# Latent attention as one list of steps, with two heads' rotary queries in one tile

**Profiler page.** One profiled execution on the slowest core, in us unless ns is written; L12 is line 12 of the kernel. 1 busy time (PEld: TensorE's weight loads), 2 busy tenths in 40 slices (PEclk: granted clock), 3 DMA queues, 4 the chain that ended last, 5 costly groups with the idle time before them and its releaser, 6 DMA issues.

```text
span 4001.0 us, 59542 instructions; the slowest of 8 cores (3990.7 to 4001.0 us)
## 1 busy us (share of the span) xinstructions
PE 3796.5 (95%) x20528; PEld 1821.7 (46%) x20528; DVE 2014.2 (50%) x2846; ACT 1682.5 (42%) x2553; POOL 352.4 (9%) x814
## 2 busy tenths in 40 slices
PE   6999999999979898999999999899999798989999
PEld 2444444444435454444444444344444354544444
DVE  3444446445366655535435444553544656555352
ACT  3444453223357675313234444432233576733130
POOL 1111110000000000000111111100000000000000
PEclk9999999999999999999999999999999899999999
DMA  6221224354410012456542212243443100033643
GB/s 154 48 48 38 48 43 69 61 90 65 86 38 23 22 22 36 67 118 125 97 112 48 59 38 43 43 78 65 85 76 63 38 22 22 17 53 61 133 70 86
DMA packets 90240, 251.16 MB, mean 63 GB/s; under 512 B 8288, under 2 KB 8672, under 8 KB 89952
## 3 DMA queue, kind: packets, MB, share of 16 engines
q0 software_dynamic: 56736, 183.79, 27.2%
q1 hardware_dynamic: 33216, 63.57, 4.9%
HBM read 414.31 MB, written 16.78 MB: 108 GB/s over the span
## 4 chain that ended last, share of the span: by engine, by line
PE 88%; DVE 5%; ACT 3%; issue 2%; DMA 1%; POOL 0%; ACTq 0%; DVEq 0%; SPq 0%; POOLq 0%
PE psum L497 15%; PE psum L512 15%; PE psum L490 15%; PE psum L657 10%; PE psum L644 5%; PE psum L729 5%; PE psum L1196 3%; PE psum L1149 3%; PE psum L1175 3%; PE psum L1177 2%; PE psum L1124 2%; PE psum L693 1%; DVE hT L471 1%; PE psum L707 1%; PE psum L1060 1%
## 5 line engine op out<-in xcount | busy, mean ns | idle before, releaser
L490 PE MATMUL psum<-hT,ring 128*128 128x512 bf16 x2816 | 641.6, 379 | 9.7 <-DVE hT L471 7.3
L497 PE MATMUL psum<-hT,ring 128*128 128x512 bf16 x2816 | 639.3, 380 | 0.0
L512 PE MATMUL psum<-f_u,ring 128*128 128x512 bf16 x2816 | 611.4, 379 | 0.0
L657 PE MATMUL psum<-ring,hT 128*128 128x512 bf16 x2048 | 482.1, 380 | 4.5 <-DMA ring<-wts 4.5
L1682 POOL DMA_DIRECT2D ring<-wts x394 | 213.5, 544 | 2851.9 <-PE psum L497 1137.9
L1402 ACT ACTIVATE m_P<-psum,m_rk 128x512 bf16<-128x512 f32 (+3 forms) x640 | 374.6, 620 | 151.3 <-PE psum L1180 86.1
L490 PEld LDWEIGHTS psum<-hT,ring 128*128 128x128 bf16 x2816 | 275.4, 98 | 347.7 <-issue 19.6
L497 PEld LDWEIGHTS psum<-hT,ring 128*128 128x128 bf16 x2816 | 276.2, 98 | 334.2 <-issue 4.1
L512 PEld LDWEIGHTS psum<-f_u,ring 128*128 128x128 bf16 x2816 | 275.3, 98 | 331.8
L544 ACT ACTIVATE f_s<-f_c 128x1024 f32<-128x1024 f32 x176 | 186.0, 1057 | 513.6 <-DVE f_c L581 513.6
L539 ACT ACTIVATE f_c<-psum,prm_s 128x1024 f32<-128x1024 f32 x176 | 211.9, 1204 | 400.8 <-PE psum L490 400.8
(11 more groups left out here) (131 smaller groups left out, 4009.9 us busy)
## 6 DMA issues: line engine op xcount, KB each, us to landing
ring<-wts POOLq DMA_DIRECT2D x258, 512.0 KB, 5.2
ring<-wts POOLq DMA_DIRECT2D x128, 352.0 KB, 4.6
xT<-xin SPq DMA_DIRECT2D x32, 512.0 KB, 17.7
r_cs<-rrope SPq DMA_DIRECT2D x32, 512.0 KB, 4.1
xout<-xT SPq DMA_DIRECT2D x32, 512.0 KB, 4.7
m_rope<-mrope SPq DMA_DIRECT2D x24, 512.0 KB, 4.1
ring<-wts POOLq DMA_DIRECT2D x8, 288.0 KB, 4.9
rmask_s<-rmask SPq DMA_DIRECT2D x1, 256.0 KB, 13.1
```

The lines of the kernel that those rows point to most:

```text
L490: mm = te.matmul(psum[:, g0 + tt, :], w[:, c, 128:256], hT[:, T * 2 + tt, c, :], start=c == 0, stop=c == 7)
L497: mm = te.matmul(psum[:, g0 + 2 + tt, :], w[:, c, 0:128], hT[:, T * 2 + tt, c, :], start=c == 0, stop=c == 7)
L512: mm = te.matmul(psum[:, b, :], wo[kk // 11][:, kk % 11, :], f_u[:, kk, tt * 512:(tt + 1) * 512], start=kk == 0, stop=kk == NF - 1)
L657: mm = te.matmul(psum[:, b, :], hT[:, it, c, blk * 128:(blk + 1) * 128], ret_w[(which, 'ab'[c // 4])][:, c % 4, :], start=c == 0, stop=c == 7)
```

**Starting point.**

- time before, 3 runs: 4138.14 us median, 4004.11 to 4241.33 us
- the profiled execution: 4002.22 us
- its span, core 1 (slowest; the cores 3990.7 to 4001.0): 4001.0 us
- granted TensorE clock, mean of the cores: 0.985 to 0.987
- PE busy: 3796.5 us (95%)
- DVE, ACT, POOL busy: 2014.2, 1682.5, 352.4 us
- shares of the chain that ended last: PE 88%, DVE 5%, ACT 3%, issue 2%, DMA 1%

**Task.**

```python
c_q, c_kv, k_rope = split(rms_norm(x) @ w_in, [384, 640])        # D_MODEL 1024, SEQ 2048
q = (rms_norm(c_q) @ w_qb).reshape(B, S, 8, 192)                 # 128 plain columns + 64 rotary ones
kv = (rms_norm(c_kv) @ w_kvb).reshape(B, S, 8, 256)
k_nope, v = kv[..., :128], kv[..., 128:]
k = concatenate([k_nope, broadcast(k_rope)])                     # one rotary key for all heads
q, k = rms_norm(q), rms_norm(k)                                  # each head by itself
q[..., 128:], k[..., 128:] = rope(q[..., 128:]), rope(k[..., 128:])
for blk in range(16):                                            # 128 queries, keys up to their end
    p = softmax(where(chunk_mask, q[blk] @ k[:stop].T * 192 ** -0.5, MASK_VALUE))
    o[blk] = p @ v[:stop]
x = x + o @ w_out
x = x + conv_ffn(rms_norm(x))                                    # FFN_DIM 2816
```

**Patch.**

- The two lists of 160 steps become one of 320, G first. The keys and values of the second group are made head by head (`kv_pieces`) among the steps of the last query tile of the first group, for the last head in the first steps of the second group.
- The queries of a pair of heads are begun three pairs ahead (`q_pieces`) and ended two ahead, in buffers of three; those of the first pair are begun in the input stage, those of the next two beside the keys and values of group 0.
- The rotary parts of two heads stand in one tile of 128 rows without zeros (`m_qr`); the rotary keys are kept twice, each copy with zeros in the other head's rows (`m_kr`). For that `m_P` has 3 buffers, not 4, and `m_oT` 1, not 2.
- GpSimd makes the cosine products of the queries and the squares for the two norms ahead of the next channel mixer; both norms now stand among the last steps.
- At the start the weights' loads no longer stand behind the arrival of `gtab`, and VectorE's first work no longer behind `rmask`; SyncE's loads come in another order.

The diff, cut to its core (VectorE's and ScalarE's programs follow the same lists as TensorE's):

```diff
-    m_kr = place("m_kr", [128, S], BF16)
+    m_kr = place("m_kr", [128, 2, S], BF16)
...
-    m_P = place("m_P", [128, 4, 512], BF16)
+    m_P = place("m_P", [128, 3, 512], BF16)
     m_o = place("m_o", [128, 2, 4, 128], BF16)
-    m_oT = place("m_oT", [128, 2, 4, 512], BF16)
-    m_qn = place("m_qn", [128, 2, 2, 512], BF16)
-    m_qr = place("m_qr", [128, 2, 2, 512], BF16)
+    m_oT = place("m_oT", [128, 4, 512], BF16)
+    m_qn = place("m_qn", [128, 3, 2, 512], BF16)
+    m_qr = place("m_qr", [128, 3, 512], BF16)
     m_t = place("m_t", [128, 2, 512], F32)
     m_qfr = place("m_qfr", [128, 512], F32)
...
+                if tt == 2 and fc >= 4:
+                    for part in ((0,), (1, 2))[fc - 4]:
+                        pe_mla_qpart(L, 0, part, n % 8)
+                        n += 1
+                if tt == 3 and fc == 5:
+                    for head in range(2):
+                        pe_mla_qsum(L, 0, head, n % 8)
+                        n += 1
...
-    steps = [(it, hl, jb) for it in range(4) for hl in range(4) for jb in range(4 * it + 4)]
+    steps = [(G, it, hl, jb) for G in range(2) for it in range(4) for hl in range(4) for jb in range(4 * it + 4)]
...
+    def q_pieces(n):
+
+        ph = phase_of(n)
+        i = n - phase_first[ph]
+        length = phase_last[ph] - phase_first[ph] + 1
+        out = []
+        if i == 0 and ph + 2 < 16:
+            out.append((ph + 2, 5))
+        if ph + 3 < 16:
+            out += [(ph + 3, j) for j, eighth in ((0, 1), (1, 2), (2, 3), (3, 5), (4, 6), (6, 7)) if eighth * length // 8 == i]
+        return out
+
...
+    def y_pieces(n):
+
+        G, it, hl, jb = steps[n]
+        r = n - step_no[(G, it, 0, 0)]
+        return [d for d in range(8) if tile_before(G, it) and 3 + d * (4 * it + 2) // 8 == r]
+
+    def kv_pieces(n):
+
+        G, it, hl, jb = steps[n]
+        if (G, it) == (0, 3) and hl > 0:
+            return {3: [(hl - 1, 'k', 0)], 4: [(hl - 1, 'v', 0)], 5: [(hl - 1, 'k', 1), (hl - 1, 's', 0)],
+                    6: [(hl - 1, 'v', 1)], 7: [(hl - 1, 'k', 2), (hl - 1, 's', 1)], 8: [(hl - 1, 'v', 2)],
+                    9: [(hl - 1, 'k', 3), (hl - 1, 's', 2)], 10: [(hl - 1, 'v', 3)], 11: [(hl - 1, 's', 3)]}.get(jb, [])
+        if (G, it) == (1, 0) and hl < 2:
+            return {0: [(3, 'k', 0)], 1: [(3, 'k', 1), (3, 's', 0)], 2: [(3, 'k', 2), (3, 's', 1)],
+                    3: [(3, 'k', 3), (3, 's', 2)], 4: [(3, 's', 3), (3, 'v', 0)], 5: [(3, 'v', 1)], 6: [(3, 'v', 2)],
+                    7: [(3, 'v', 3)]}[hl * 4 + jb]
...
-        te.matmul(psum[:, b, 0:512 - c0], m_kn[:, hl, jb * 128:(jb + 1) * 128], m_qn[:, p, head, c0:512],
+        pe.wait_ge(*sig['dve_qn'].at((L, u, head)))
+        pe.wait_ge(*sig['dve_qr'].at((L, u)))
+        te.matmul(psum[:, b, 0:512 - c0], m_kn[:, hl, jb * 128:(jb + 1) * 128], m_qn[:, u % 3, head, c0:512],
                   start=True, stop=False)
-        mm = te.matmul(psum[:, b, 0:512 - c0], m_kr[:, jb * 128:(jb + 1) * 128], m_qr[:, p, head, c0:512],
+        mm = te.matmul(psum[:, b, 0:512 - c0], m_kr[:, head, jb * 128:(jb + 1) * 128], m_qr[:, u % 3, c0:512],
                        start=False, stop=not diag)
...
+    def pe_mla_kv1(L, hl, kind, tt):
+
+        if (hl, kind, tt) == (0, 'k', 0):
+            mla_w['kv'] = weight('mkv1')
+        b = misc((L, 1, kind, hl, tt))
+        if kind == 'k':
+            pe_mla_k(L, 1, hl, tt, b)
+        elif kind == 's':
+            pe.wait_ge(*sig['act_ksq'].at((L, 1, hl, tt)))
+            for blk in range(4):
+                mm = te.matmul(psum[:, b, blk:blk + 1], sqk(tt)[:, blk * 128:(blk + 1) * 128], ones[:, 0:1],
+                               start=True, stop=True)
+            mm.then_inc(*pe_up('pe_ks', (L, 1, hl, tt)))
+            free[b] = sig['dve_kt'].at((L, 1, hl, tt))
+        else:
+            for blk in range(4):
+                for c in range(2):
+                    mm = te.matmul(psum[:, b, blk * 128:(blk + 1) * 128], m_ckv(tt)[:, c, blk * 128:(blk + 1) * 128],
+                                   mla_w['kv'][:, c, 512 + hl * 128:512 + (hl + 1) * 128], start=c == 0, stop=c == 1)
+            mm.then_inc(*pe_up('pe_v', (L, 1, hl, tt)))
+            free[b] = sig['dve_v'].at((L, 1, hl, tt))
+
+    def pe_mla_v(L, tb):
         b = (16 + tb) % 5
...
+    def first_pieces(i):
+
+        return {0: [(0, 6)], 1: [(0, 5)], 4: [(1, 0)], 6: [(1, 1)], 8: [(1, 2)], 10: [(1, 3)], 12: [(1, 4)], 15: [(1, 6)],
+                18: [(1, 5)], 20: [(2, 0)], 22: [(2, 1)], 24: [(2, 2)], 27: [(2, 3)], 29: [(2, 4)], 31: [(2, 6)]}.get(i, [])
+
...
+        pe_mla_kv0(L)
+        pe_mla_s(L, 0)
+        pe_mla_s(L, 1)
+        for n in range(NS):
+            if n + 2 < NS:
+                pe_mla_s(L, n + 2)
+            pe_mla_pv(L, n)
+            G, it, hl, jb = steps[n]
+            if tr_piece(n):
+                pe_mla_tr(L, *tr_piece(n))
+            for d in y_pieces(n):
+                pe_mla_y(L, *tile_before(G, it), d)
+            for piece in kv_pieces(n):
+                pe_mla_kv1(L, *piece)
+            for u, j in q_pieces(n):
+                pe_mla_qpiece(L, u, j)
+            if steps[n] == (1, 3, 1, 8):
+                pe_norm(L + 1, 0, misc((L, 'norm', 0)), 'pool_sq')
+            if steps[n] == (1, 3, 3, 4):
+                pe_norm(L + 1, 1, misc((L, 'norm', 1)), 'pool_sq')
         pe_mla_tr(L, 1, 3, 3)
         for d in range(8):
             pe_mla_y(L, 1, 3, d)
-        pe_norm(L + 1, 1, 0)
 
     def act_mla_in(L):
         act_squares(L, 2)
...
+        ve.memset(m_kr[64:128, 0, :], 0.0).then_inc(*sig['dve_one'].up((L, 'a')))
+        ve.memset(m_kr[0:64, 1, :], 0.0).then_inc(*sig['dve_one'].up((L, 'b')))
...
-            ve.tensor_tensor(out=m_kr[:, tt * 512:(tt + 1) * 512], in0=m_t[:, 0, :], in1=m_t[:, 1, :], op=ALU.add
-                             ).then_inc(*sig['dve_kr'].up((L, tt)))
+            for head in range(2):
+                rows = slice(64 * head, 64 * head + 64)
+                ve.tensor_tensor(out=m_kr[rows, head, tt * 512:(tt + 1) * 512], in0=m_t[rows, 0, :], in1=m_t[rows, 1, :],
+                                 op=ALU.add).then_inc(*sig['dve_kr'].up((L, tt, head)))
+            sig['dve_kr'].also((L, tt))
...
-        ve.tensor_tensor(out=m_t[:, 0, :], in0=m_xg[:], in1=m_rope[:, j % 2, 0, :], op=ALU.mult
-                         ).then_inc(*sig['dve_t'].up((L,) + u + (0,)))
-        dve.wait_ge(*sig['pe_rot'].at((L,) + u))
+        dve.wait_ge(*sig['pe_rot'].at((L, u)))
         ve.tensor_tensor(out=m_t[:, 1, :], in0=psum[:, misc_bank[(L, u, 'rot')], :], in1=m_rope[:, j % 2, 1, :],
-                         op=ALU.mult).then_inc(*sig['dve_t'].up((L,) + u))
-        dve.wait_ge(*sig['dve_t'].at((L,) + u))
-        for head in range(2):
-            rows = slice(64 * head, 64 * head + 64)
-            ve.tensor_tensor(out=m_qr[rows, p, head, :], in0=m_t[rows, 0, :], in1=m_t[rows, 1, :], op=ALU.add
-                             ).then_inc(*sig['dve_qr'].up((L,) + u + (head,)))
+                         op=ALU.mult).then_inc(*sig['dve_t'].up((L, u)))
+        dve.wait_ge(*sig['dve_t'].at((L, u)))
+        dve.wait_ge(*sig['pool_t'].at((L, u)))
+        if u >= 3:
+            dve.wait_ge(*sig['pe_s'].at((L, phase_last[u - 3])))
+        ve.tensor_tensor(out=m_qr[:, u % 3, :], in0=m_t[:, 0, :], in1=m_t[:, 1, :], op=ALU.add
+                         ).then_inc(*sig['dve_qr'].up((L, u)))
...
+    def pool_mla_t(L, u):
+
+        j = 4 + u // 8 * 4 + u % 8 // 2
+        loads_until(pe_pos[('pe_rot', (L, u))])
+        pool.wait_ge(*sig['in_mrope%d' % (j % 2)].at((L, j)))
+        pool.wait_ge(*sig['dve_xg'].at((L, u, 1)))
+        pool.wait_ge(*sig['dve_qr'].at((L, u - 1)) if u > 0 else sig['dve_kr'].at((L, 3)))
+        po.tensor_tensor(out=m_t[:, 0, :], in0=m_xg[:], in1=m_rope[:, j % 2, 0, :], op=ALU.mult
+                         ).then_inc(*sig['pool_t'].up((L, u)))
+
+    def pool_squares(L, ti):
+
+        loads_until(pe_pos[('pe_s', (L - 1, step_no[(1, 3, 2 * ti, 0)]))])
+        pool.wait_ge(*sig['dve_qn'].at((L - 1, 15, 1)))
+        pool.wait_ge(*norm_sum_done(*norm_before[(L, ti)]))
+        x_ready(pool, L, ti)
+        for c in range(8):
+            x = xT[:, c, ti * 512:(ti + 1) * 512]
+            po.tensor_tensor(out=sq8[:, c, :], in0=x, in1=x, op=ALU.mult).then_inc(*sig['pool_sq'].up((L, ti, c)))
 
 
 
...
-        act_squares(L + 1, 1)
-        act_rstd(L + 1, 1)
...
+        dve.wait_ge(*sig['in_prm'].at('done'))
+        dve_ret_h(0, 0, range(8))
...
-        dve.wait_ge(*sig['in_rmask'].at('done'))
...
+        loads_until(-1)
         pool.wait_ge(*sig['const'].at('half'))
         pool.wait_ge(*sig['in_gtab'].at('done'))
         for s in range(2):
-            pool_ret(4 * s)
+            L = 4 * s
+            pool_ret(L)
+            for u in range(16):
+                pool_mla_t(L + 2, u)
+            pool_squares(L + 3, 0)
+            pool_squares(L + 3, 1)
         loads_until(None)
```

(137 more changed lines are left out.)

397 lines of the change are left out of this document (170 added, 227 removed).

**Forecast.** The prediction took TensorE to bound the kernel, 3796.5 of 4001.0 us busy. Gains of 75 + 10 + 14, about 99 us of 4004, gave 3905 us, 8 times in 10 between 3855 and 3975 us.

**Outcome.** Change in run time: +1.0%.

The changed kernel took 4043.65 and 4043.98 us, the kernel before 4003.26 and 4004.11 us. The ratio is 1.010, with a 95% interval from 1.0057 to 1.0144: slower by 1%, where 2.5% faster was forecast. Core 1's span was 4038.5 us at a clock of 0.989 in the changed kernel, and 4001.0 us at 0.987 before.

The account below looks back on a forecast made before the run.

Parts of the forecast that it names:

- its idle time in short tiles and at the group change: Attention: TensorE waits for the query chain through VectorE, 24.5 us for the normed rotary query and 13.8 us for the rotated.
- 60 to 65% of 125 us of idle time in the two attentions: Both attentions: share of TensorE's idle time to be won by beginning queries three pairs ahead, 38 us each, 75 in all.
- the three short stretches that it names: Attention, where eight short steps hide a query chain, groups change, and at the end: TensorE idle 10.8, 10.6 and 5.1 us.
- its other side: Attention steps: second group's keys and values and GpSimd's products cost 128 us, giving about 4035 us; no separate chance given.
- 99 us of gain: Whole kernel: forecast sum of 75 us idle time, 10 us clock and 14 us at the start, of 4004 us.
- short tiles would become bound by VectorE: Short attention tiles: a pair of short steps costs VectorE about 10 us against some 7 us on TensorE.
- The 10 us from a clock kept up: Attentions: two 30 us stretches at clock 0.8 lose 4 to 6 us each per attention; half comes back.
- The 14 us at the start: Kernel start: weights' loads wait 17.8 us for a small table; with DMA full, 14 us come back, not 18.

**Why the prediction was wrong.**

The main cause of the outcome: the keys and values of the second group of heads were made piece by piece among the steps of attention, through two PSUM banks that they share with queries, sums, transposes and outputs. With them alone put back into a block of their own, through five banks, the kernel took 3996 us, 48 us less than the changed kernel's 4044 us and level with the 4004 us of before. The stretch over the change of groups (the last tile of 512 queries of the first group and the first tile of the second) went from 111.4 to 134.0 us with the change and back to 110.1 us with the block. With the same pieces one to a step in steps 1 to 14 of a head, where they had stood in 9 steps, the kernel took 4032 to 4035 us, 10 us less, and TensorE's waits for the bank of the keys in the last tile of the first group fell from 10.8 to 3.9 us. That the two banks are what these pieces wait for is read from the traces and borne out by this run; no run gave the pieces more banks.

Point by point:

- That TensorE sets the time, and that its idle time in short tiles and at the group change is what can be won, was right as a reading of the kernel before. TensorE still waits for the same thing, 27.5 us for the normed rotary query where it was 24.5 us.
- That 60 to 65% of 125 us of idle time in the two attentions would be won, 75 us, is the step that failed. None of it was: TensorE was idle for 61.6 us in the first attention before, for 81.9 us with the change and for 65.3 us with the block. The step counted the waits that the change removes as gain, 38 us per attention where the three short stretches that it names hold 26.5 us, and did not follow the work to where it goes. Two things were wrong in it. First, the pieces moved in among the steps where the groups change brought new waits and a lower clock behind them, about 45 us in both attentions. The prediction had this as its other side, the two shared banks included, but as a delay of 0.2 us in each of 640 steps, from a loaded ScalarE and from GpSimd's products, and gave it little chance; that the 4035 us it gave lie near the measured 4044 us is luck, as it set 128 us of cost against 99 us of gain where the runs show about 45 us against almost nothing. The loss sits in the 35 steps of each attention that hold the pieces and in what follows them, and ScalarE is busy only 53.81 of 85.2 us in the tile that holds most of them. GpSimd's cosine products are not the cause: with them back on VectorE the kernel took 4042.5 to 4049.2 us. What counts is how long a bank is held, and how densely the pieces ask for the banks. A key tile holds one for 2.2 to 3.9 us, as its square on ScalarE can stand behind exponentials and its eviction on VectorE stands behind the square.
- Second, beginning the queries three pairs of heads ahead gained nothing that can be seen. The first tile of queries of the first group of heads fell from 30.9 to 21.3 us, as hoped, but the queries now made beside that group's keys lengthened the stage ahead from 88.6 to 98.3 us. Together they were 119.5 us and are 119.6 us. The prediction had said that short tiles would become bound by VectorE; it did not follow that to the stage in which the moved work lands, where VectorE was already busy for 25.63 of 28.10 us while the keys and values were made. That VectorE sets the length of this stage is the likeliest reading and is not shown. It isn't the longest single wait there: in the kernel with the block and with the first pair's rotation asked for two key tiles later, that wait fell from 3.5 to 1.9 us and the time stayed at 3996 us.
- The other edits took something back, too. The third tile of the first group, almost without gaps before at 45.3 us, takes 50.1 us, and 49.9 us with the block. TensorE's longest wait in it is for exponentials, 3.1 us where it was 0.4. Over the span these waits took 12.9 us before, 19.2 us with the change and 24.3 us with the block. The same change left the probabilities 3 buffers, not 4, and, with one buffer for the transposed outputs, put all output products of a tile into about the first quarter of the next one. No run took these two apart from the lookahead, so the cause of this part stays open.
- The 10 us from a clock kept up did not come. The clock of the first group's short tile rose from 0.78 to 1.00, but it fell from 0.93 to 0.82 while the keys and values ahead of it were made, and was 0.83 in the second group's first tile, in both cases beside waits of TensorE. The block alone brought the latter to 0.95.
- The 14 us at the start did not come. The prediction named the full DMA and still took 14 of the 18 us that the loads of weights wait for a small table. With the weights issued earlier the first matmul stood at 10.37 us, not 32.23, but the first tile of x came in four pieces 7.6 to 8.6 us apart, and the first statistics stood at 38.81 us against 37.68 us with the old order of loads put back. The DMA engines were 0.94 to 0.96 busy over the first 50 us with either order, and there the earlier load only delayed another.
- At the end of the attention the norms moved ahead shortened the stretch behind the last scores by 4.3 us (18.1 to 13.8 us), but the tile in which they now stand grew by 1.7 us (56.3 to 58.0 us). That leaves 2.6 us in the first attention and 2.4 us in the second; no run had this part alone.

The Trainium skill, "Perfetto Trace Analysis", section "Matmuls", says that independent matmul groups should rotate through different PSUM banks so that the eviction of one overlaps the next. The trace agrees: keys held one of two banks for 2.2 to 3.9 us, while TensorE came to the next step of full width after 0.66 us where nothing held it (scores at 1320.15 and 1320.81 us in the kernel with the pieces spread), and it waited for the eviction of keys in each attention; with five banks in a block it never did.

**What to carry to other kernels.**

What follows is a rule of thumb drawn from this one case. Before work is slipped between the steps of a tuned pipeline, price its hold on the shared buffers and not only the engines' time: from the write of TensorE to the end of the last eviction, with whatever stands ahead of it in the evicting engines' programs. If the pieces per interval times that hold come near the number of banks, the in-order program of TensorE stops for them, and the block that was to be hidden may be cheaper with five banks than hidden with two. And when a wait is removed by starting earlier, look at the stage in which the work now lands; if the engine that does it is already nearly full there, expect that the time may only be moved, as it was here (9.6 us off one tile, 9.7 us onto the stage ahead).

**What the runs showed of the hardware.**

VectorE's product of a normed query, both inputs in SBUF, took 747 ns without GpSimd. With the cosine products on GpSimd it took 1024 ns in the mean, between 737 and 1655 ns with a median of 751. The 26 of 64 that ran beside no GpSimd product took 737 to 746 ns; of the 38 that did, 10 took about 751 ns and 28 took 1014 ns or more, up to 0.9 us longer than alone. With the products back on VectorE the mean was 746 ns. The Trainium skill, "SBUF — State Buffer", section "Who interferes with whom", says that a VectorE instruction with two inputs in SBUF contends with a GpSimd instruction that reads SBUF; the trace agrees, with those 28 products.

The same product of 128 x 512 took 684 ns on VectorE and 1287 ns in the mean (median 1160) on GpSimd.
